# A two-layer hybrid trunk on eight cores: attention units scaled by VectorE and turned in bf16, first scores and pool matmuls moved, last norm without GpSimd

### What was edited?

The unit's scale and its turn change. `unit_scale` becomes four ops of 128 columns which multiply by the root and by a row of gains and write bf16; the turn is a bf16 matmul against a bf16 identity; `unit_y` becomes a plain copy. The gains come as a new input, loaded by SP into a free part of the arena after the pool windows are done, and multiplied by `1 - lam_init` on VectorE at step 5.5.

```diff
-            e.tensor_tensor(out=OS[:, b, 0:4, :], in0=OS[:, b, 0:4, :],
-                            in1=RZ[:, b, 16:20].unsqueeze(2).to_broadcast([128, 4, 128]), op=ALU.mult).then_inc(*dve_o.up((l, i, "scaled")))
+            e.wait_ge(*dve_grow.at(l))
+            for blk in range(4):
+                ins = e.scalar_tensor_tensor(out=OSB[:, b, blk, :], in0=OS[:, b, blk, :], scalar=RZ[:, b, 16 + blk:17 + blk], in1=GROW,
+                                             op0=ALU.mult, op1=ALU.mult)
+            ins.then_inc(*dve_o.up((l, i, "scaled")))
...
-                ins = e.transpose(PS[:, 7, blk * 128:(blk + 1) * 128], OS[:, i % 2, blk, :], IDF[:])
+                ins = e.matmul(PS[:, 7, blk * 128:(blk + 1) * 128], OSB[:, i % 2, blk, :], IDB[:], start=True, stop=True)
...
-            e.tensor_scalar(out=HY[:, 2 + U["h"], U["y0"]:U["y0"] + 512], in0=PS[:, 7, :], scalar1=GSUB[:, l:l + 1],
-                            scalar2=None, op0=ALU.mult).then_inc(*psum.empty(("yb", l, i)))
+            e.tensor_copy(out=HY[:, 2 + U["h"], U["y0"]:U["y0"] + 512], in_=PS[:, 7, :]).then_inc(*psum.empty(("yb", l, i)))
...
+            e.wait_ge(*dve_pool.at((l, 1)))
+            e.dma_start(out=GROW, in_=subln[l]).then_inc(*grow_in.up(l))
```

```diff
         for l in range(2):
+            state["fb"] = 3
...
-            for j in range(2):
-                for t in range(NT):
-                    e.wait_ge(*dve_pool.at((l, j)))
-                    bk = next_bank()
...
             scores(l, 0)
+            while waiting:
+                rope(waiting.pop())
             scores(l, 1)
+            while sums:
+                bound_sums(*sums.pop(0))
             for g in range(len(STEPS)):
...
+                if g in POOLED_AT:
+                    pooled_mm(l, *POOLED_AT[g])
...
+    POOLED_AT = dict(zip((0, 2, 4, 7, 8, 18), [(j, t) for j in range(2) for t in range(NT)]))
+            todo += [(g + 0.1, ev_pooled, (l, j, t)) for g, (j, t) in POOLED_AT.items()]
```

```diff
-    ADA_MM = dict(zip((3, 15, 27, 39, 51, 60, 70, 80), range(8, 24, 2)))
-    ADA_TURN = dict(zip((5, 17, 29, 41, 53, 62, 72, 82), range(8, 24, 2)))
+    ADA_MM = dict(zip((3, 13, 25, 37, 49, 61, 70, 80), range(8, 24, 2)))
+    ADA_TURN = dict(zip((5, 17, 29, 41, 53, 63, 72, 82), range(8, 24, 2)))
...
-            U.update(out=end, square=end + 3.5, root=end + 7, scale=end + 8.6, turn=end + 11, y=end + 12.5)
+            U.update(out=end, square=end + 3.5, root=end + 7, scale=end + 8.6, turn=end + 11, y=end + 11.9)
...
-                if g == 12:
+                if g == 9:
                     bound_spread(l, 1, 7)
...
-                if g == 9:
+                if g == 8:
                     bound_root(l, 1)
...
-            todo = [(-1, bound_max, (l, 1)), (6.2, bound_prod, (l, 1)), (9.2, bound_neg, (l, 1)), (12.2, bound_bias, (l, 1))]
+            todo = [(-1, bound_max, (l, 1)), (5.5, gain_row, (l,)), (6.2, bound_prod, (l, 1)), (8.6, bound_neg, (l, 1)), (8.9, bound_bias, (l, 1))]
```

```diff
+        def gained(m, s):
+            lo, hi = STRETCH[s]
+            e.activation(out=xs(m, lo, hi), in_=xs(m, lo, hi), func=AF.Copy, scale=SVT[:, 48 + m:49 + m]).then_inc(*act_gain.up((m, s)))
...
                 sq(NF, m, s)
+                gained(m, s)
...
             if s > 0:
                 resid_last(6, s)
+                scaled(s - 1, (0,))
             resid_last(7, s)
             add_squares(NF, 6, s, 15 + 2 * s)
-            gained(6, s)
-            gained(7, s)
             if s > 0:
-                scaled(s - 1, (0,))
+                scaled(s - 1, (1,))
...
-            for m in range(4, 8):
-                ins = e.tensor_tensor(out=xs(m, lo, hi), in0=xs(m, lo, hi), in1=rstd(NF, s), op=ALU.mult)
-            ins.then_inc(*pool_y.up(s))
```

More of the change, by code:

```diff
@@ L226, in build @@
     const_lam = count("const_lam", 16)
+    grow_in = count("grow_in", 16)
+    dve_grow = count("dve_grow")
+    idb_done = count("idb_done")
     const_sp = count("const_sp", 16)
@@ L235, in build @@
     dve_y = count("dve_y")
-    pool_y = count("pool_y")
+    act_gain = count("act_gain")
     dve_v = count("dve_v")
@@ L657, in pv, with pooled_mm @@
                 ins.then_inc(*pe_pv.up((l, g)))
+        def pooled_mm(l, j, t):
+            key = ("pm", l, j, t)
+            for w in psum.take(key, 7):
+                e.wait_ge(*w)
+            e.wait_ge(*dve_pool.at((l, j)))
+            e.matmul(PS[:, 7, :], WPBD[:, l * 2 + j, :], POOLED[:, j, tile(t)], start=True, stop=True).then_inc(*psum.fill(key))
         def turn(l, U):
@@ L736, in pe_program @@
                         bound_sums(*sums.pop(0))
-            while waiting:
-                rope(waiting.pop())
-            for j in range(2):
-                for t in range(NT):
-                    e.wait_ge(*dve_pool.at((l, j)))
-                    bk = next_bank()
-                    key = ("pm", l, j, t)
-                    for w in psum.take(key, bk):
-                        e.wait_ge(*w)
-                    e.matmul(PS[:, bk, :], WPBD[:, l * 2 + j, :], POOLED[:, j, tile(t)], start=True, stop=True
-                             ).then_inc(*psum.fill(key))
-            while sums:
-                bound_sums(*sums.pop(0))
             for cc in range(2):
@@ L1166, in act_program @@
                     bound_root(l, 0)
-            for j in range(2):
-                for t in range(NT):
-                    key = ("pm", l, j, t)
-                    e.wait_ge(*psum.full(key))
-                    e.activation(out=POOLED[:, j, tile(t)], in_=PS[:, psum.bank(key), :], func=AF.Copy,
-                                 scale=SVT[:, 56 + 2 * l + j:57 + 2 * l + j]).then_inc(*psum.empty(key))
+            e.wait_ge(*dve_pool.at((l, 1)))
             for g in range(len(STEPS)):
                 exp(l, g)
-                if g == 9:
+                if g == 8:
                     bound_root(l, 1)
@@ L1271, in gained @@
         def gained(m, t):
-            lo, hi = STRETCH[t] if m >= 6 else (t * 512, t * 512 + 512)
+            lo, hi = t * 512, t * 512 + 512
             e.wait_ge(*act_sq.at((NF, t, m)))
@@ L1281, in scaled @@
             e.wait_ge(*act_rstd.at((NF, s)))
-            e.wait_ge(*dve_acc.at(("gained", 7, s)))
+            e.wait_ge(*dve_acc.at(("gained", 5, stretch_tile(s))))
+            e.wait_ge(*act_gain.at((7, s)))
             for half in halves:
@@ L1503, in ffn, with ev_pooled @@
             ffn_done.append(key)
+        def ev_pooled(l, j, t):
+            key = ("pm", l, j, t)
+            e.wait_ge(*psum.full(key))
+            e.tensor_scalar(out=POOLED[:, j, tile(t)], in0=PS[:, 7, :], scalar1=SVT[:, 56 + 2 * l + j:57 + 2 * l + j],
+                            scalar2=None, op0=ALU.mult).then_inc(*psum.empty(key))
         def lam_sums():
@@ L1753, in pool_program @@
             in_slot[i] = key
-        for s in range(4):
-            lo, hi = STRETCH[s]
-            e.wait_ge(*act_rstd.at((NF, s)))
-            e.wait_ge(*dve_acc.at(("gained", 7, s)))
-            for m in range(4, 8):
-                ins = e.tensor_tensor(out=xs(m, lo, hi), in0=xs(m, lo, hi), in1=rstd(NF, s), op=ALU.mult)
-            ins.then_inc(*pool_y.up(s))
     def sp_program(e):
@@ L1802, in sp_program @@
                 ks = slice(4 * half, 4 * half + 4)
-                if half == 1 and s < 4:
-                    e.wait_ge(*pool_y.at(s))
-                else:
-                    e.wait_ge(*dve_y.at((s, half)))
+                e.wait_ge(*dve_y.at((s, half)))
                 e.dma_start(out=yout[:, ks, lo:hi], in_=xs(ks, lo, hi)).then_inc(*y_out.up((s, half)))
```

13 lines of the change are left out of this document (10 added, 3 removed).

### Where does the old version spend its time?

How to read it: one execution, slowest core, us unless ns; L and a number is a source line. 1 busy time by engine, 2 the same in 40 slices (tenths; PEclk the granted TensorE clock), 3 DMA queues, 4 the chain that set the end, 5 groups by cost and what they waited for, 6 DMA issues and landing times.

```text
span 1297.6 us, 22319 instructions; the slowest of 8 cores (1295.6 to 1298.0 us)
## 1 busy us (share of the span) xinstructions
PE 1208.6 (93%) x7416; PEld 607.4 (47%) x7416; DVE 548.4 (42%) x986; ACT 547.7 (42%) x794; POOL 146.4 (11%) x215
## 2 busy tenths in 40 slices
PE   2799989899999999999999988999999999999995
PEld 1444456554444444444445444655444444444445
DVE  1358847556311111112345884765631111121346
ACT  2584699957411111101157568995741111111112
POOL 2012420000010000000010242000000000000005
PEclk9999999999999999999999998999999999999998
DMA  9864345433074643133342332543215232323315
GB/s 179 200 140 79 66 59 86 79 58 52 16 122 72 96 67 65 33 51 57 55 66 58 74 66 50 89 77 66 49 17 92 39 66 36 62 45 52 55 29 195
DMA packets 33897, 94.60 MB, mean 73 GB/s; under 512 B 5504, under 2 KB 11008, under 8 KB 33024
## 3 DMA queue, kind: packets, MB, share of 16 engines
q0 software_dynamic: 24336, 75.41, 36.4%
q1 hardware_dynamic: 9456, 17.78, 4.1%
HBM read 158.09 MB, written 10.49 MB: 130 GB/s over the span
## 4 chain that ended last, share of the span: by engine, by line
PE 78%; ACT 7%; DVE 6%; DMA 4%; issue 4%; DVEq 0%; ACTq 0%; POOL 0%; POOLq 0%; SPq 0%
PE PS L828 29%; PE PS L855 10%; PE PS L811 6%; PE PS L788 6%; PE PS L651 5%; PE PS L539 5%; ACT ARENA L1058 4%; PE PS L865 4%; PE PS L635 3%; PE PS L555 2%; PE PS L900 2%; DMA RING<-w_ada 2%; DMA RING<-w_in 2%; PE PS L571 1%; DVE ARENA L1303 1%
## 5 line engine op out<-in xcount | busy, mean ns | idle before, releaser
L828 PE MATMUL PS<-HY,RING 128*128 128x512 bf16 x1728 | 374.6, 379 | 1.2 <-DVE ARENA L1502 1.2
L828 PEld LDWEIGHTS PS<-HY,RING 128*128 128x128 bf16 x1728 | 168.7, 98 | 204.3 <-issue 2.5
L1502 DVE TENSOR_TENSOR ARENA<-PS,XB 128x512 bf16<-128x512 f32 x132 | 84.5, 685 | 329.2 <-PE PS L828 271.1
L1073 ACT ACTIVATE XB<-PS 128x512 bf16<-128x512 f32 x132 | 70.7, 596 | 356.4 <-PE PS L828 315.9
L1058 ACT ACTIVATE ARENA<-PS,NBA 128x1024 bf16<-128x1024 f32 x176 | 186.4, 1113 | 15.9 <-PE PS L636 15.0
L936 ACT ACTIVATE SQ<-X 128x512 bf16<-128x512 f32 (+1 forms) x118 | 70.6, 614 | 205.1 <-DVE X L1495 173.0
L1495 DVE SCALAR_TENSOR_TENSOR X<-PS,MOD,X 128x512 f32<-128x512 f32 x90 | 67.4, 750 | 165.3 <-PE PS L865 127.9
L539 PE MATMUL PS<-HY,RING 128*128 128x512 bf16 x528 | 123.9, 383 | 5.3 <-DVE TMPF L1298 2.5
L855 PE MATMUL PS<-ARENA,RING 128*128 128x512 bf16 x576 | 126.3, 379 | 1.9 <-DVE ARENA L1502 1.4
L651 PE MATMUL PS<-ARENA 128*128 128x129 bf16 x1408 | 109.9, 223 | 0.3 <-ACT ARENA L1058 0.3
L651 PEld LDWEIGHTS PS<-ARENA 128*128 128x128 bf16 x1408 | 82.2, 99 | 36.2 <-issue 33.8
(11 more groups left out here) (168 smaller groups left out, 1223.8 us busy)
## 6 DMA issues: line engine op xcount, KB each, us to landing
RING<-w_ffn_in POOLq DMA_DIRECT2D x44, 512.0 KB, 6.3
RING<-w_ada POOLq DMA_DIRECT2D x36, 512.0 KB, 7.4
RING<-w_in POOLq DMA_DIRECT2D x17, 512.0 KB, 7.2
RING<-w_ffn_out POOLq DMA_DIRECT2D x16, 512.0 KB, 6.1
X<-xin SPq DMA_DIRECT2D x6, 1024.0 KB, 9.4
RING<-w_out POOLq DMA_DIRECT2D x8, 512.0 KB, 8.3
yout<-X SPq DMA_DIRECT2D x8, 512.0 KB, 4.7
ARENA<-w_ada POOLq DMA_DIRECT2D x6, 512.0 KB, 25.8
```

The lines of the kernel that those rows point to most:

```text
L828: ins = e.matmul(PS[:, base + t, :], slot[:, k, jj * 128:jj * 128 + 128], HY[:, k, tile(t)], start=(k == 0), stop=(k == 7))
L1073: e.activation(out=XB[:, b, :], in_=PS[:, psum.bank(key), :], func=AF.Silu).then_inc(*psum.empty(key))
L1502: e.tensor_tensor(out=ACTB[:, j, tile(t)], in0=PS[:, psum.bank(key), :], in1=XB[:, len(ffn_done) % 3, :], op=ALU.mult).then_inc(*psum.empt ...
```

### How long did it take before?

| | |
|---|---|
| median of the runs | 1302.13 us (1301.48 to 1367.4) |
| profiled execution | 1299.72 us; span 1297.6 us on the page, 1298.0 us on core 5, which the trace rows show |
| TensorE matmuls | 1208.6 us busy, 93% of the span |
| VectorE, ScalarE, GpSimd | 548.4, 547.7 and 146.4 us busy |
| chain that ended last | PE 78%, ACT 7%, DVE 6%, DMA 4%, issue 4% |
| exps of attention (line 1058) | 176 of 128x1024, 186.4 us busy |
| PV matmuls (line 651) | 1408, 109.9 us busy |

### What was expected?

TensorE was taken as busiest, with attention about level between TensorE and ScalarE, so order causes the losses. Gains 8.05 + 1.6 + 5.2 + 3.2 + 2.6 - 1.2 = 19.4 gave 1282.7 us; range 1276 to 1291.

### Did it help?

Change in run time: -1.1%.

The changed kernel takes **1287.98 us** (median of four runs) where the kernel before takes 1302.1: a ratio of 0.9892, 95% interval 0.987 to 0.9915. Three of the four lie between 1287.67 and 1288.08; in the fourth, 1441.91, the cores of one die showed a lower granted clock, and such runs are left out of the ratio and of all that follows. That is 14.1 us less, inside two per cent, as forecast; the predicted time was 1282.7, so 5.3 of the 19.4 us did not come.

What follows compares the result with a forecast made beforehand.

Steps and rivals of the forecast that it cites:

- The start: Start of attention, both layers: exp 0 directly follows the last q/k square, without six pool evictions between; gain 3.63 + 4.42 = 8.05 us.
- Steps 0 to 18: First attention steps, now holding six pool matmuls, with bound and conditioning moved earlier: gain 0.6 + 1.0 us over both layers.
- The pool matmuls: Six matmuls joining steps 0, 2, 4, 7, 8 and 18: 0.28 us each, TensorE behind by about 0.5 up to step 6.
- The bound: Its root, moved a step earlier in steps 0 to 18, waits for VectorE's product: 0.6 us taken, between nothing and 1.05.
- The periods: Three 13.92 us attention periods a layer fall to about 13.05 through earlier conditioning and shorter turns: gain 3 x 0.87 x 2 = 5.2.
- The scale at nothing: Four scale ops of 128 columns cost VectorE 0.25 us more a unit, costed at nothing because its wait for TensorE's turn covers it.
- Exps 54 to 72: Late attention, conditioning moved from 60 to 61 and unit 7's y earlier: the 1.51 us wait goes, gain 1.6 x 2 = 3.2.
- the last norm: Final norm: gains on ScalarE, both scaling halves on VectorE, two stores earlier; a new 1.5 us wait replaces 2.23; gain 2.6.
- The banks: Counter reset shifts later banks: layer 1 gets a second gate-loop wait, -1.2 us; down projection -0.6 and +0.7, nil.
- the turn is no faster: Rival, attention turns: bf16 matmuls gain nothing over transposes; 2.4 us less gain, about 1285; chance 0.12.
- the clock falls and stays: Rival, attention: repeated short pauses hold TensorE at 1.2 GHz; gain gone from 28 steps, about 1325 us with 60; chance 0.05.
- the other two rivals: Start not reached, first scores still wait: about 1291 us, chance 0.10; ScalarE never waits: about 6 us more gain, 1277, chance 0.10.

### Why was the prediction right, and where it was not?

**The start** held: 3.4 and, with the banks, 4.8, where 3.63 and 4.42 less 0.6 were named. By the letter its sign failed: exp 0 came at 167.90 on core 5, later than 166.5. But the last q/k square began 2.12 later there as well (167.37, before 165.25), ahead of all that changed in the start. Of the 1.0 more in layer 1, 0.6 are two waits in the q/k projection (core 5: 1.57 to 1.26 for VectorE's products, 0.55 to 0.28 for ScalarE's copies), which the sum did not have. What the prediction put in half a sentence (the clock should hold) is a term of its own: 3.4 by the undone start, 2.35 by the waits of the kernel before on core 5. Without it the first steps would have lost more than twice as much.

**Steps 0 to 18 are the first failed step**: +1.6 named, -1.8 measured. Two terms of it were mis-sized. *The pool matmuls* were let into a slack of 0.17 a step and a lead of 0.6. One takes 0.32 of TensorE (169.93 to the next scores at 170.25), not 0.28. A take of bank 7 in the step after one waits 0.23 (at 176.31 and at 180.24): from the pool matmul's start to the next in that bank it is 1.49, so that "over a step" between two takes was not enough. With conditioning and its turn the lead is used up by exp 6. The run with them late prices them at 1.27 + 1.40 in these steps (1.42 + 1.38 where the clock held) and 0.73 + 0.38 in the first period, 3.8 in all, where the sum had about nothing. *The bound* was priced by the wrong victim: I looked at the root that would wait for VectorE's product (0.6 named, 0.37 measured) and not at what stands behind the bound in VectorE's own queue. That is the division of unit 0, late by 1.0; the run that puts the read behind it (with two pool matmuls in idle places) is 0.72 and 0.62 below the run with none, on cores whose clock held in both. The read alone was not moved in any run.

**The periods are the second**: 5.2 named, 1.9 measured. The regular period is 13.33, not 13.05. The conditioning does what was said of it (0.77 to 0.22; 0.3 named), but the root was taken to follow its exp at once, and it waits 0.23 for squares that VectorE finishes late. The turn gives 0.29 a period where 0.40 was in the sum, and the gap that it was to close is still 0.19. Of the 0.87 a period, moreover, the working shows only 0.47 + 0.29; for the other 0.11 it gives no reason. The first period gained nothing. A pool matmul stands in step 18, but it is not that alone: without it the period is 13.33 / 13.58, and with it but the scale in one operation 13.42 / 13.77. *The scale at nothing* thus held in the regular periods and failed elsewhere: behind root 18 the four operations cost 0.98 / 0.35, and eight of them take 2.18 to 2.19, where 1.8 was reckoned. The chain from "y sooner" to ScalarE is real, but shorter than I made it.

**Exps 54 to 72** held (3.0 for 3.2), and so did **the last norm**: the wait in stretch 1 is 1.39 (1.5 named), none comes in the next two stretches, and the norm is worth about 2.3 (2.6 named). Its three parts came too: 0.84 for TensorE's wait (2.23 to 1.39; 0.7 named), 0.36 on VectorE's last chain (the last statistics wait 1.07 for its sum and waited 1.43; 0.4 named), and from there to the end of the span 1.1 less (8.9 for 9.9; 1.5 named). **The banks** were right in every wait: a second 1.0 at the gate loop, one of 1.4 at the down projection.

**The rivals.** That the turn is no faster fell: undone with its scale, it costs 1.8 by stretches, and by itself 0.23 a period. The rule of the Trainium skill (Perfetto Trace Analysis, section Transposes), by which it would gain nothing, is not what the trace shows: four bf16 matmuls against the identity take 0.39, four fp32 transposes 0.61. Transposes in bf16 were not tried, so this compares the two forms as the kernels had them and not the operations by themselves. That the clock falls and stays did not happen, but its mechanism did, in small: at the hole before the PVs of unit 1 it fell to 0.50 on two cores of the changed kernel in layer 0 and, with the scale alone undone, on seven in layer 1, and rose again. The start was reached and ScalarE does wait, so the other two rivals fell as well.

By stretches 6.2 are missing against the sum: 3.4 in steps 0 to 18, 3.3 in the periods, and the others level out. The time fell inside the range all the same, because start, exps 54 to 72 and last norm, which held, carry most of it. The first part and the first period are shown by repair: with the read behind the division and the pool matmuls in idle places 5.7 come back (0.2 of it by the clock). In the regular period no run went below 13.33; that its rest is the gaps of 0.19 and 0.22 and the root's 0.23 is read from the trace and was not taken away.

### What carries over to other kernels?

Work moved out of a pause into a pipelined stage is not hidden by slack counted per step: add up what one engine has to do in the first few steps, its waits for a bank that is used every step among it, and compare it with the lead it can build up. When a small step goes earlier on an in-order engine, ask first which large operation now stands behind it, and who waits for that. Where a gap closes, read what the next engine was doing in it: the root that had always followed at once was only on time because its exp was late.

### What did the runs show of the hardware?

The same wait did not always bring the clock down. In the last norm TensorE waited 2.08 to 2.25 on every core, in the kernel before and in the run with the norm undone: before, the next 44 matmuls took 4.96 on all eight cores; in the other run 6.5 to 6.6 on six of them and 4.96 on two. In these two kernels the pause was thus worth either nothing or 1.6 more than itself. The shorter hole before the PVs of unit 1, where TensorE waits 0.58 for VectorE's division, did the same: in the changed kernel the clock fell at it on two of eight cores in layer 0 (0.7 longer to root 18) and on none in layer 1, in the run with the scale alone undone on three and on seven.
